# Routing of a mixture-of-experts layer: token lists scattered tile by tile inside the merge stage, slot table built with slots on partitions

## The chip, the cores and the metric

The kernel runs on one core of one Trainium2 chip. The metric is the device time of one execution in microseconds (us); lower is better. A core has five engines that run their own instruction streams and meet only at semaphores: TensorE (PE, with its weight loads shown as PEld), VectorE (DVE), ScalarE (ACT), GpSimd (POOL) and SyncE (SP). SP, POOL and ACT also issue DMAs.

## The reference

The reference is one layer of a streaming encoder, on 2048 tokens of width 1024. A token-mixing half (differential attention and a pooling mixer, merged and projected with `w_out`) is followed by a channel-mixing half: 32 experts, of which each token takes four. What the change touches is the routing between the halves:

```python
logits = (xt @ w_router) + b_router
top_v, top_i = lax.top_k(logits, TOP_K)          # 4 of 32 experts
probs = jax.nn.softmax(top_v, axis=-1)
order = jnp.argsort(top_i.reshape(-1))           # tokens grouped by expert
xs = xt[tok_s]
gu = lax.ragged_dot(xs, w_gate_up, group_sizes) + b_gate_up[eid_s]
y = lax.ragged_dot(act, w_down, group_sizes) + b_down[eid_s]
out = zeros.at[tok_s].add(y * w_s)
```

## The kernel before, in words

The kernel is a row of stages (`modulate`, `normalise`, `project`, `pool_mix`, `attend`, `branches`, `merge`, `dispatch`, `experts`, `combine`, called in that order by `build`). Each stage is a block in which every engine has its own program. At the end of a block every engine drains, the stage's semaphores are cleared, and all engines meet in a barrier; nothing of a stage begins before that.

**merge** (line 1258) loads `w_out` and splits it into two parts, and then walks over 16 tiles of 128 tokens. For tile t, POOL's `load` (lines 1295 to 1301) issues two DMAs for the tile's input; ACT's `high` (1328) and DVE's `low` (1363) split it; PE's `product` (1405) multiplies it with `w_out` (48 matmuls); ACT's and DVE's `norms` (1334 and 1367) normalise it, add the residual, and normalise again, the last instruction being line 1395; PE's `turn` (1420) transposes, ACT's `columns` (1347) copies, PE's `route` (1430) computes the 32 router logits, and DVE's `logits` (1397) adds the bias and writes them into the shared tile `g.logits`. Two buffers are kept for most tiles, so `load` of tile t waits until `norms` of tile t-2 is through (`u2_ready`, line 1298). The order of the work on an engine is written out by `pipeline` (line 1048): at step n an engine does each of its parts for tile n minus that part's lag, in the order of the list. PE's list is `[(route, 2), (product, 0), (turn, 1)]`, ACT's `[(high, 0), (columns, 2), (norms, 1)]`, DVE's `[(logits, 3), (low, 0), (norms, 1)]`. The steady steps are a hardware loop of two steps, with tile numbers in registers.

**dispatch** (line 1443) starts when all logits are there. DVE takes the top 8 and their indices of each tile (1531, 1532), makes one-hot masks of all tiles at once (1537 to 1541), and waits for two matmuls (1517, 1518) that give each token's rank within its tile and each tile's counts. From the counts it derives how many slots of 512 rows each expert needs, where each expert's rows start, and a running offset per tile (1549 to 1566); then the row of each of the 2048 x 4 (token, expert) pairs (1568 to 1571, `g.pos`). Only then does POOL scatter the token numbers: 64 indirect DMAs, one for each tile and choice, each writing 128 numbers of 4 bytes into the list `tok_d` (1505 to 1509), and wait for them to land (1510). Beside the scatters DVE builds the table of slots (expert and number of 128-row tiles of each of 47 slots) as tiles of 32 x 48 elements per partition, repeated on all partitions (1573 to 1589).

**experts** (line 1592) loops over the slots. POOL reads a slot's 512 token numbers (`gather`, 1700) and gathers the rows; SP streams the expert's weights; PE multiplies; results go to `y_d`. **combine** (line 2058) gathers each token's four rows of `y_d` by `g.pos`, weights them with `g.prob` and adds the residual.

Of the kernel before, what the change touches and what calls it, by code (L numbers as in the profile page):

```python
# [26 lines left out]
I32 = mybir.dt.int32  # L27
# [6 lines left out]
P = 128  # L34
# [1223 lines left out]
def merge(nc, a, g):  # L1258

    with ExitStack() as ctx:  # L1260
# [14 lines left out]
        rt = sb("e_rt", [P, 2, 2])  # L1275
        psm = ps("e_psm", [P, 2, 2, BANK])
# [8 lines left out]
        routed, logit, dl = sem("e_routed"), sem("e_logit"), sem("e_dl")  # L1285
        block = ctx.enter_context(nc.Block())
# [4 lines left out]
        def _(pool):  # L1291
            nc.gpsimd.dma_start(wr[:, :, :], a.w_router[0].rearrange("(k p) e -> p k e", p=P)).then_inc(small, 16)
            nc.gpsimd.dma_start(br[:, :], a.b_router.to_broadcast([P, E])).then_inc(small, 16)

            def load(t, r):
                if not early(t, 2):
# [3 lines left out]
                nc.gpsimd.dma_start(mraw[:, r], mt[:, :, ds(t * P, P)]).then_inc(min_[r], 16)  # L1300
                nc.gpsimd.dma_start(x[:, r], a.x[0][ds(t * P, P), :]).then_inc(xin[r], 16)

            pipeline(pool, [(load, 0)], NT)

        @block.sync
        def _(sp):
            for k in range(KD):
                sp.dma_start(raw[:, k], w_out[k]).then_inc(wloaded[k], 16)
            sp.dma_start(rows[:, :, :].rearrange("p n d -> p (n d)"), g.outgain_d.to_broadcast([P, 4 * D])).then_inc(rows_in, 16)

# [7 lines left out]
            for r in range(2):  # L1318
                sp.wait_ge(x1st[r], 8 * NT)
                sp.wait_ge(u2st[r], 8 * NT)  # L1320

# [36 lines left out]
        def _(dve):  # L1358
# [38 lines left out]
            def logits(t, r):  # L1397
                dve.wait_ge(routed, t + 1)
                nc.vector.tensor_tensor(g.logits[:, ds(t * E, E)], psr[:, r, 0:E], br[:, :], ALU.add).then_inc(logit, 1)

            pipeline(dve, [(logits, 3), (low, 0), (norms, 1)], NT)

        @block.tensor
        def _(pe):
# [25 lines left out]
            def route(t, r):  # L1430
                pe.wait_ge(u2t_ready, t * 2 + 2)
                if not early(t, 2):
                    pe.wait_ge(logit, t - 1)
                if early(t, 1):
                    pe.wait_ge(small, 32)
                for k in range(KD):
                    ins = nc.tensor.matmul(psr[:, r, 0:E], u2t[:, r, k, :], wr[:, k, :], start=(k == 0), stop=(k == KD - 1))
                ins.then_inc(routed, 1)

            pipeline(pe, [(route, 2), (product, 0), (turn, 1)], NT)  # L1440


def dispatch(nc, a, g):
# [3 lines left out]
    with ExitStack() as ctx:  # L1447
        sb, ps, sem = allocators(nc, ctx)
        S1 = SLOTS + 1
        C = NT * TOPK  # L1450
        iota_e = sb("d_iota_e", [P, C, E])
        iota_s = sb("d_iota_s", [P, E, S1])
        before = sb("d_before", [P, P])
        ones = sb("d_ones", [P, P])
        tokid = sb("d_tokid", [P, NT], I32)
        zeros = sb("d_zeros", [P, (SLOTS + 1) * SLOT // P], I32)
        top = sb("d_top", [P, NT, 8])
        index = sb("d_index", [P, NT, 8], U32)
        idx = sb("d_idx", [P, C])
        hot = sb("d_hot", [P, C, E])  # L1460
        mask = sb("d_mask", [P, NT, E])
        tot = sb("d_tot", [P, NT, E])
# [4 lines left out]
        run = sb("d_run", [P, NT, E])  # L1467
        prod = sb("d_prod", [P, NT, E])
        posf = sb("d_posf", [P, NT, TOPK])
        ended = sb("d_ended", [P, E, S1])  # L1470
        begun = sb("d_begun", [P, E, S1])
        slotf = sb("d_slotf", [P, 2, S1])
        cnt = sb("d_cnt", [P, S1])
        tmp4 = sb("d_tmp4", [P, NT, TOPK])
        psum1 = sb("d_psum1", [P, NT])
        psr = ps("d_psr", [P, BANK])
        psn = ps("d_psn", [P, BANK])
        consts, cleared, zeroed, dl, pl = sem("d_consts"), sem("d_clr"), sem("d_zero"), sem("d_dl"), sem("d_pl")
        masked, ranked, powers, diffs = sem("d_masked"), sem("d_ranked"), sem("d_pow"), sem("d_diff")
        placed, scattered = sem("d_placed"), sem("d_scat")  # L1480
        block = ctx.enter_context(nc.Block())

        @block.sync
        def _(sp):
            sp.wait_ge(cleared, 1)
            sp.dma_start(g.tok_d.rearrange("(p c) o -> p (c o)", p=P), zeros[:, :]).then_inc(zeroed, 16)
# [735 lines left out]
```

## Time and profile before

| what | value |
|---|---|
| time, median of 3 runs | 6452.92 us (6451.55 to 6453.91) |
| the profiled execution: its time, and the span of its trace | 6450.12 us, 6447.0 us |
| busy: PE, PEld, DVE, ACT, POOL | 5403.6, 4344.9, 3404.3, 2237.4, 644.9 us |
| merge and dispatch in the trace | from about 2676 to 2987 us, and on to 3113 us |

Times in a trace are microseconds from the start of the span, or ns where marked. A row of the timeline gives the start, the duration, the engine, the line of the kernel, the operation with its output and input tiles, and in brackets the idle time of that engine before it with what released it. A row that groups instructions gives the count, the busy time and the mean of one in ns, and the idle time before them. DMA-issuing instructions on POOL are listed with the time that POOL spent on the issue; the data lands later. `POOLq` rows are those of POOL's sequencer. Rows with "MATMUL" have modelled ends.

### The profile page before, as it was taken

How to read it: one execution, taken by the hardware profiler on the slowest of the kernel's cores; microseconds unless marked ns; L12 is line 12 of the kernel's file. 1: busy time of each engine (PE TensorE's matmuls, PEld its weight loads, DVE VectorE, ACT ScalarE, POOL GpSimd, SP SyncE). 2: the span in 40 equal slices, each digit the busy share in tenths (PEclk: the TensorE clock that was granted, in tenths of full speed). 3: DMA queues.
4: the chain of work that ended last, by engine and by line, in shares of the span. 5: the costliest groups of instructions: out<-in, count | busy, mean ns of one | idle time of the engine just before them, and what ended most of it. 6: DMA issues, size and time to landing. Idle time of an engine off the chain costs nothing. (4 is left out here: it accounts for less than half of the span.)

```text
span 6447.0 us, 85903 instructions
## 1 busy us (share of the span) xinstructions
PE 5403.6 (84%) x25755; PEld 4344.9 (67%) x25756; DVE 3404.3 (53%) x5592; ACT 2237.4 (35%) x3745; POOL 644.9 (10%) x643
## 2 busy tenths in 40 slices
PE   7699999667887869794599998999998988999970
PEld 2588988546665657673477876777776767887760
DVE  1554000256766754334355557766566586566557
ACT  1411111156766730121233335433234353233331
POOL 0000000011211100002200001100001020000004
PEclk8799999879999989896799999999999999999995
DMA  5212212245535433331355448755357596456358
GB/s 186 72 69 75 73 67 75 81 148 173 181 119 148 173 111 118 119 127 53 109 179 171 168 148 294 249 186 190 125 175 252 177 331 208 149 167 205 132 170 313
DMA packets 692346, 1009.55 MB, mean 157 GB/s; under 512 B 36416, under 2 KB 516909, under 8 KB 682195
## 3 DMA queue, kind: packets, MB, share of 16 engines
q1 hardware_dynamic: 610644, 733.47, 33.7%
q0 software_dynamic: 58208, 231.53, 11.2%
q10 hardware_dynamic: 23328, 42.48, 1.7%
q8 instruction: 87, 1.43, 0.1%
q14 instruction: 79, 0.65, 0.0%
HBM read 771.53 MB, written 235.81 MB: 156 GB/s over the span
## 5 line engine op out<-in xcount | busy, mean ns | idle before, releaser
L1830 DVE TENSOR_TENSOR x_wl<-x_raw,x_wh 128x2048 fp32r<-128x2048 f32 x444 | 1012.2, 2288 | 480.5 <-ACT x_wh L1749 480.5
L1979 PE MATMUL x_psb<-x_wh,x_xh 128*128 128x512 f32 x2592 | 1047.8, 404 | 51.9 <-DVE x_y L1890 30.2
L1982 PE MATMUL x_psb<-x_wh,x_xl 128*128 128x512 f32 x2592 | 1023.8, 395 | 0.0
L1749 ACT CAST x_wh<-x_raw 128x2048 fp32r<-128x2048 f32 x444 | 840.8, 1909 | 508.4 <-PE x_psb L1982 377.1
L1981 PE MATMUL x_psb<-x_wl,x_xh 128*128 128x512 f32 x2268 | 899.3, 397 | 0.0
L1979 PEld LDWEIGHTS x_psb<-x_wh,x_xh 128*128 128x128 f32 x2592 | 496.0, 191 | 169.2 <-DVE x_y L1890 40.3
L1982 PEld LDWEIGHTS x_psb<-x_wh,x_xl 128*128 128x128 f32 x2592 | 495.8, 191 | 106.7
L1979 PE MATMUL x_psb<-x_wh,x_ah 128*128 128x512 f32 x1296 | 531.4, 410 | 35.3 <-DVE x_al L1856 32.5
L1982 PE MATMUL x_psb<-x_wh,x_al 128*128 128x512 f32 x1296 | 517.2, 399 | 0.0
L1981 PEld LDWEIGHTS x_psb<-x_wl,x_xh 128*128 128x128 f32 x2268 | 435.6, 192 | 84.5
L955 DVE TENSOR_REDUCE t_mx<-t_pss 128x1 f32<-128x512 f32 (+3 forms) x640 | 380.8, 608 | 187.5 <-PE t_pss L1011 95.9
L593 PE MATMUL j_psz<-uth,j_wh 128*128 128x512 f32 x1152 | 449.0, 390 | 16.6 <-DVE j_wl L546 16.6
L1981 PE MATMUL x_psb<-x_wl,x_ah 128*128 128x512 f32 x1134 | 453.3, 400 | 0.0
L593 PE MATMUL j_psz<-utl,j_wh 128*128 128x512 f32 x1152 | 448.9, 390 | 0.0
L593 PE MATMUL j_psz<-uth,j_wl 128*128 128x512 f32 x1152 | 448.7, 389 | 0.0
L892 ACT ACTIVATE t_pr<-t_pss,t_negm 128x512 f32<-128x512 f32 (+3 forms) x640 | 392.2, 624 | 88.6 <-DVE t_negm L965 87.3
L1868 DVE TENSOR_TENSOR x_gu<-x_psb,x_brow 128x512 f32<-128x512 f32 x324 | 222.2, 686 | 309.5 <-PE x_psb L1986 303.2
L1775 ACT CAST x_ah<-x_pst 128x256 fp32r<-128x256 f32 x324 | 120.0, 370 | 734.8 <-PE x_pst L1970 575.5
L1007 PE MATMUL t_pss<-t_kh,t_qs 128*128 128x512 f32 (+3 forms) x640 | 288.4, 451 | 87.5 <-DVE t_qs L934 44.7
L1028 PE MATMUL t_pso<-t_v,t_at 128*128 128x128 f32 x2176 | 291.1, 290 | 69.6 <-ACT t_ost L923 68.3
L546 DVE TENSOR_TENSOR j_wl<-j_raw,j_wh 128x2048 fp32r<-128x2048 f32 x22 | 50.4, 2292 | 525.1 <-ACT j_wh L538 514.9
L1028 PEld LDWEIGHTS t_pso<-t_v,t_at 128*128 128x128 f32 x2176 | 265.5, 200 | 77.9 <-ACT t_at L914 58.2
(314 smaller groups left out, 8846.1 us busy)
## 6 DMA issues: line engine op xcount, KB each, us to landing
x_raw<-in_w_gate_up SPq DMA_DIRECT2D x592, 512.0 KB, 5.3
x_raw<-in_w_down SPq DMA_DIRECT2D x296, 512.0 KB, 4.8
y_d<-t_blank SPq DMA_DIRECT2D x8, 12288.0 KB, 57.2
y_d<-x_y ACTq DMA_DIRECT2D x162, 256.0 KB, 5.0
x_brow<-in_b_gate_up POOLq DMA_DIRECT2D x37, 1024.0 KB, 5.8
zt_d<-j_z SPq DMA_DIRECT2D x144, 256.0 KB, 2.1
wm<-in_w_mod SPq DMA_DIRECT2D x12, 2048.0 KB, 8.0
j_raw<-in_w_in POOLq DMA_DIRECT2D x22, 1024.0 KB, 6.2
```

What stands on the lines that cost most here:

```text
L593: ins = nc.tensor.matmul(out, still, moving, start=(k == 0 and j == 0), stop=(k == KD - 1 and j == 2))
L892: nc.scalar.activation(pr[:, i % 2, s, b * BANK:b * BANK + w], pss[:, seq[i, s, b] % SR, 0:w], ACT.Exp, bias=negm[:, i % 2, s:s + 1], accu ...
L955: ins = nc.vector.tensor_reduce(mx[:, s, b:b + 1], pss[:, seq[i, s, b] % SR, 0:width(i, b)], AX, ALU.max)
L1007: nc.tensor.matmul(pss[:, n % SR, 0:w], still, kh[par][:, s, c], start=True, stop=False)
L1028: ins = nc.tensor.matmul(pso[:, :], at[:, t, :], v[par][:, t, :], start=(t == 0), stop=(t == i))
L1749: nc.scalar.copy(wh[i % RAW][:, :, :], raw[:, i % RAW]).then_inc(whi, 1)
L1775: nc.scalar.copy(ah[:, 2 * c:2 * c + 2, j * P:(j + 1) * P], pst[:, 0:2 * P].rearrange("p (k t) -> p k t", k=2)).then_inc(ahi, 1)
L1830: nc.vector.tensor_tensor(wl[i % RAW][:, :, :], raw[:, i % RAW], wh[i % RAW][:, :, :].bitcast(F32), ALU.subtract).then_inc(wlo, 1)
L1868: nc.vector.tensor_tensor(gu[:, b], sums, brow[:, :, c * W:(c + 1) * W], ALU.add).then_inc(dl, 1)
L1979: nc.tensor.matmul(out, still, wk, start=(k == 0), stop=False)
L1981: nc.tensor.matmul(out, still, vk, start=False, stop=False)
L1982: ins = nc.tensor.matmul(out, low[:, k, t], wk, start=False, stop=False)
```

## The change

Ranks are counted as the tiles of `merge` go by. A running sum `g.acc` of the masks of all earlier tiles stands in the place of the totals, so a tile's rank is known without the counts of all tiles: `before @ mask + ones @ acc` on PE. The list of tokens is no longer packed by slot; each expert has a list of 2048 rows of its own in `tok_d`, so that a row's place needs no start of the expert. POOL scatters a tile's four choices six steps later (`LATE = 6`), each step doing `load(n)` and then `scatter(n - 6)`. After all tiles `dispatch` adds to `g.pos` the difference between list and slot, for `combine`. The slot table is computed with one slot on each partition (tiles of 32 elements), turned into a row by three matmuls, and has a third entry, the block of `tok_d` in which the slot's tokens lie. POOL's and DVE's programs in `merge` are written out without a hardware loop; PE's and ACT's keep theirs. The list is cleared in `merge` (256 KB by SP in place of 96 KB in `dispatch`).

```diff
@@ merge: POOL @@
+                if t >= 2:
                     pool.wait_ge(mlo, t - 1)
                     pool.wait_ge(u2_ready, t - 1)
                     pool.wait_ge(x1st[r], (t - r) * 8)
+            def scatter(t):
+                pool.wait_ge(placed, t + 1)
+                if t == 0:
+                    pool.wait_ge(zeroed, 16)
+                for k in range(TOPK):
+                    c = t * TOPK + k
+                    nc.gpsimd.indirect_dma_start(g.tok_d, bass.IndirectOffsetOnAxis(ap=g.pos[:, c:c + 1], axis=0),
+                                                 tokid[:, t:t + 1], None).then_inc(g.scattered, 16)
+            load(0, 0)
+            load(1, 1)
+            nc.gpsimd.memset(zeros[:, :], 0).then_inc(cleared, 1)
...
+            for n in range(2, NT + LATE):
+                if n < NT:
+                    load(n, n % 2)
+                if n >= LATE:
+                    scatter(n - LATE)
@@ merge: SP, after the loads of w_out and rows @@
+            sp.wait_ge(cleared, 1)
+            sp.dma_start(g.tok_d.rearrange("(p c) o -> p (c o)", p=P), zeros[:, :]).then_inc(zeroed, 16)
@@ merge: DVE @@
             def logits(t, r):
-                nc.vector.tensor_tensor(g.logits[:, ds(t * E, E)], psr[:, r, 0:E], br[:, :], ALU.add).then_inc(logit, 1)
-            pipeline(dve, [(logits, 3), (low, 0), (norms, 1)], NT)
+                nc.vector.tensor_tensor(lg[:, r], psr[:, 0, 0:E], br[:, :], ALU.add).then_inc(logit, 1)
+            def choose(t, r):
+                dve.wait_ge(logit, t + 1)
+                link(nc.vector.max(top, lg[:, r]))
+                link(nc.vector.max_index(index[:, r], top, lg[:, r]))
+                link(nc.vector.tensor_copy(idx[:, r], index[:, r, 0:TOPK]))
+                link(nc.vector.tensor_tensor(g.hot[:, t], iota_e[:, :, :], idx[:, r].to_broadcast([P, TOPK, E]), ALU.is_equal))
+                nc.vector.tensor_reduce(mask[:, r], g.hot[:, t].rearrange("p k e -> p e k"), AX, ALU.add).then_inc(masked, 1)
...
+                nc.vector.tensor_tensor(g.acc[:, 1 - r], g.acc[:, r], mask[:, r], ALU.add).then_inc(masked, 1)
+            def take_rank(t, r):
+                dve.wait_ge(ranked, t + 1)
+                nc.vector.tensor_tensor(row_at[:, r], psr[:, 1, 0:E], base_e[:, :], ALU.add).then_inc(rank_read, 1)
+            def place(t, r):
+                dve.wait_ge(rank_read, t + 1)
+                link(nc.vector.tensor_tensor(prod[:, r], g.hot[:, t], row_at[:, r].unsqueeze(1).to_broadcast([P, TOPK, E]), ALU.mult))
+                link(nc.vector.tensor_reduce(posf[:, r], prod[:, r], AX, ALU.add))
+                nc.vector.tensor_copy(g.pos[:, t * TOPK:(t + 1) * TOPK], posf[:, r]).then_inc(placed, 1)
+            stages = ((take_rank, 5), (logits, 3), (low, 0), (norms, 1), (place, 5), (choose, 3))
+            for n in range(NT + 5):
...
@@ merge: PE @@
+            def rank(t, r):
+                pe.wait_ge(masked, 2 * t + 1)
...
+                nc.tensor.matmul(at, before[:, :], mask[:, r], start=True, stop=False)
+                nc.tensor.matmul(at, ones[:, :], g.acc[:, r], start=False, stop=True).then_inc(ranked, 1)
-            pipeline(pe, [(route, 2), (product, 0), (turn, 1)], NT)
+            pipeline(pe, [(rank, 4), (route, 2), (product, 0), (turn, 1)], NT)
@@ dispatch: POOL (the 64 scatters of lines 1505 to 1509 are gone) @@
+            pool.wait_ge(g.scattered, 16 * NT * TOPK)
+            pool.sem_inc(landed, 1)
@@ dispatch: PE @@
-            nc.tensor.matmul(psr[:, :], before[:, :], flat, start=True, stop=True).then_inc(ranked, 1)
-            nc.tensor.matmul(psn[:, :], ones[:, :], flat, start=True, stop=True).then_inc(ranked, 1)
+            nc.tensor.matmul(psn[:, 0:E], ones[:, :], g.acc[:, NT % 2], start=True, stop=True).then_inc(counted, 1)
+            pe.wait_ge(listed, 1)
+            for n in range(3):
+                ins = nc.tensor.matmul(pst[0:1, n * P:(n + 1) * P], cols[:, n:n + 1], g.ident[:, :], start=True, stop=True)
+            ins.then_inc(turned, 1)
@@ dispatch: DVE (lines 1530 to 1541, 1549 to 1550 and 1563 to 1589 are replaced by) @@
+            dve.wait_ge(counted, 1)
+            link(nc.vector.tensor_copy(count[:, :], psn[:, 0:E]))
...
+            link(nc.vector.tensor_scalar(ended[:, :], cm, slot_of[:, 0:1], None, ALU.is_le))
...
+            nc.vector.tensor_tensor(cols[:, 2:3], cols[:, 2:3], slot_of[:, :], ALU.add).then_inc(listed, 1)
...
+            dve.wait_ge(turned, 1)
+            link2(nc.vector.tensor_copy(g.table[0:1, :].rearrange("p (n s) -> p n s", n=3),
+                                        pst[0:1, 0:3 * P].rearrange("p (n s) -> p n s", n=3)[:, :, 0:S1]))
+            dve.wait_ge(landed, 1)
+            link2(nc.vector.tensor_tensor(moved[:, :, :], hot, last[:, :].unsqueeze(1).to_broadcast([P, NT * TOPK, E]), ALU.mult))
+            link2(nc.vector.tensor_reduce(posf[:, :], moved[:, :, :], AX, ALU.add))
+            link2(nc.vector.tensor_tensor(g.pos[:, :], g.pos[:, :], posf[:, :], ALU.add))
@@ experts: POOL @@
+        def part(eng, s):
+            return eng.value_load(g.table[0:1, ds(s + 2 * (SLOTS + 1), 1)], min_val=0, max_val=E * MAXB - 1)
-                    nc.gpsimd.dma_start(tok[:, :], tokv[ds(s, 1)].rearrange("s p j -> p (s j)")).then_inc(tokin, 16)
+                    nc.gpsimd.dma_start(tok[:, :], tokv[ds(part(pool, s), 1)].rearrange("s p j -> p (s j)")).then_inc(tokin, 16)
```

## Rows read from the trace of the kernel before

**Rows 1.** Stretches: length, busy us of PE, PEld, DVE, ACT, POOL; clock; DMA

```profile
2721.00:2960.00 239.00, 215.69 (x987) 178.39 (x986) 96.64 (x137) 63.57 (x124) 20.20 (x28) 0.89 0.35 121
2987.00:3020.00 33.00, 3.75 (x4) 1.17 (x4) 26.35 (x97) 1.54 (x2) 4.94 (x8) 0.55 0.01 3
3020.00:3105.00 85.00, 0.00 (x0) 0.00 (x0) 13.99 (x14) 0.00 (x0) 65.18 (x64) 0.50 0.02 1
```

**Rows 2.** Scatters on POOL: count, busy and mean, idle before; issue to landing

```profile
L1508 POOL DMA_INDIRECT tok_d<-d_tokid,pos x64 | 65.4, 1021 | 46.3 <-DVE pos L1571 27.1 <-issue 19.2
DMA to landing us min/median/max: 2.1/3.6/8.0
```

**Rows 3.** Timeline of dispatch: its ends, and the first scatters beside DVE

```profile
2987.70 0.20 DVE L1531 MAX8 d_top<-logits 128x8 f32<-128x32 f32 x1 [0.96 <-PEq L131]
...
3019.33 0.20 DVE L1571 CAST pos<-d_posf 128x64 int32<-128x64 f32 x1
3019.44 1.75 DVE L1573 TENSOR_TENSOR d_ended<-d_iota_s,d_cum 128x1536 f32<-128x1536 f32 x1
3019.82 2.33 POOL L1508 DMA_INDIRECT tok_d<-d_tokid,pos  x1 [27.06 <-DVE pos L1571]
3021.22 1.76 DVE L1574 TENSOR_TENSOR d_begun<-d_iota_s,d_start 128x1536 f32<-128x1536 f32 x1
3022.45 1.40 POOL L1508 DMA_INDIRECT tok_d<-d_tokid,pos  x1 [0.30 <-issue]
...
3103.42 0.97 POOL L1508 DMA_INDIRECT tok_d<-d_tokid,pos  x1 [0.30 <-issue]
3113.76 1.28 ACT L1746 ACT_TABLE_LOAD   x1 [117.11 <-PEq L131]
```

**Rows 4.** POOL's sequencer draining at the end of dispatch, merge and experts (lines 1447, 1260, 1594)

```profile
L1447 POOLq DRAIN  x1: 5283/5283/5283, 3106.9 to 3106.9; - x1
L1260 POOLq DRAIN  x1: 6450/6450/6450, 2948.4 to 2948.4; - x1
L1594 POOLq DRAIN  x1: 6359/6359/6359, 6207.9 to 6207.9; - x1
```

**Rows 5.** Timeline of one steady merge tile, without the matmuls of product

```profile
2825.47 1.23 DVE L1395 TENSOR_TENSOR e_u<-e_u,e_rows 128x1024 f32<-128x1024 f32 x1
2827.49 0.89 POOL L1300 DMA_DIRECT2D e_mraw<-mt_d  x1 [15.27 <-DVE e_u L1395]
2832.63 1.04 ACT L1332 CAST e_mh<-e_mraw 128x1024 fp32r<-128x1024 f32 x1 [8.70 <-DMA e_mraw<-mt_d]
2833.58 0.58 ACT L1352 COPY e_u2t<-e_pst 128x512 f32<-128x512 f32 x1
2833.70 1.22 DVE L1365 TENSOR_TENSOR e_ml<-e_mraw,e_mh 128x1024 fp32r<-128x1024 f32 x1 [6.90 <-ACT e_mh L1332]
```

**Rows 6.** Timeline of merge's last tile: end of norms, router product

```profile
2978.97 1.22 DVE L1395 TENSOR_TENSOR e_u<-e_u,e_rows 128x1024 f32<-128x1024 f32 x1
2982.89 3.62 PE L1437 MATMUL e_psr<-e_wr,e_u2t 128*128 128x32 f32 x16 [0.68 <-ACT e_u2t L1352]
```

**Rows 7.** Groups on DVE in dispatch, by shape

```profile
L1565 DVE TENSOR_TENSOR d_run<-d_run,d_tot 128x32 f32<-128x32 f32 x15 | 2.9, 192 | 0.5
L1570 DVE TENSOR_REDUCE d_posf<-d_prod 128x16 f32<-128x512 f32 x4 | 2.7, 687 | 0.1
L1537 DVE TENSOR_TENSOR d_hot<-d_iota_e,d_idx 128x2048 f32<-128x2048 f32 x1 | 2.3, 2292 | 0.0
```

**Rows 8.** Waits in merge, 2721 to 2980 us (who waited for whom: total, times, longest)

```profile
ACT e_mh L1332 <- DMA e_mraw<-mt_d: 113.8, 13, 9.2
PE e_psr L1437 <- ACT e_u2t L1352: 24.0, 15, 4.5
```

**Rows 9.** Start of experts: value loads of POOL, and ACT's second weight piece

```profile
L1641 POOLq TENSOR_LOAD <-table x3: 295/308/525, 3112.9 to 3123.2; - x3
3136.35 1.90 ACT L1749 CAST x_wh<-x_raw 128x2048 fp32r<-128x2048 f32 x1 [6.66 <-DMA x_raw<-in_w_gate_up]
```

More of the change, by code:

```diff
@@ L1275, in merge @@
         rt = sb("e_rt", [P, 2, 2])
+        iota_e = sb("e_iota", [P, TOPK, E])
+        base_e = sb("e_base", [P, E])
+        before = sb("e_before", [P, P])
+        ones = sb("e_ones", [P, P])
+        tokid = sb("e_tokid", [P, NT], I32)
+        zeros = sb("e_zeros", [P, E * T // P], I32)
+        lg = sb("e_lg", [P, 2, E])
+        index = sb("e_index", [P, 2, 8], U32)
+        idx = sb("e_idx", [P, 2, TOPK])
+        mask = sb("e_mask", [P, 2, E])
+        row_at = sb("e_rowat", [P, 2, E])
+        prod = sb("e_prod", [P, 2, TOPK, E])
+        posf = sb("e_posf", [P, 2, TOPK])
         psm = ps("e_psm", [P, 2, 2, BANK])
@@ L1403, in _ @@
+            stages = ((take_rank, 5), (logits, 3), (low, 0), (norms, 1), (place, 5), (choose, 3))
+            for n in range(NT + 5):
+                for fn, lag in stages:
+                    if 0 <= n - lag < NT:
+                        fn(n - lag, (n - lag) % 2)
         @block.tensor
@@ L1449, in dispatch @@
         S1 = SLOTS + 1
[L1450 to L1453, printed above, removed]
+        slot_of = sb("d_slot", [P, 1])
+        first_of = sb("d_first", [P, E])
         ones = sb("d_ones", [P, P])
[L1455 to L1462, printed above, removed]
         count = sb("d_count", [P, E])
@@ L1568, in _ @@
-            for k in range(TOPK):
-                link(nc.vector.tensor_tensor(prod[:, :, :], h4[:, :, k, :], run[:, :, :], ALU.mult))
-                link(nc.vector.tensor_reduce(posf[:, :, k], prod[:, :, :], AX, ALU.add))
-            nc.vector.tensor_copy(g.pos[:, :], posf[:, :, :].rearrange("p t k -> p (t k)")).then_inc(placed, 1)
-            link(nc.vector.tensor_tensor(ended[:, :, :], iota_s[:, :, :], cm.to_broadcast([P, E, S1]), ALU.is_ge))
-            link(nc.vector.tensor_tensor(begun[:, :, :], iota_s[:, :, :], start[:, :].to_broadcast([P, E, S1]), ALU.is_ge))
@@ L1580, in _ @@
+            link(nc.vector.tensor_scalar(sel[:, :], start[:, :], slot_of[:, 0:1], None, ALU.is_le))
+            link(nc.vector.tensor_tensor(sel[:, :], sel[:, :], ended[:, :], ALU.subtract))
+            link(nc.vector.tensor_reduce(cols[:, 0:1], ended[:, :], AX, ALU.add))
+            link(nc.vector.tensor_scalar(cols[:, 0:1], cols[:, 0:1], float(E - 1), None, ALU.min))
+            link(nc.vector.scalar_tensor_tensor(out=last[:, :], in0=start[:, :], scalar=float(SLOT), in1=count[:, :],
                                                 op0=ALU.mult, op1=ALU.add))
-            link(nc.vector.tensor_tensor(begun[:, :, :], begun[:, :, :], count[:, :].to_broadcast([P, E, S1]), ALU.mult))
@@ L1589, in _ @@
-            link(nc.vector.tensor_copy(g.table[:, :], slotf[:, :, :].rearrange("p n s -> p (n s)")))
+                link(nc.vector.scalar_tensor_tensor(out=cols[:, 1:2], in0=cnt[:, :], scalar=float(j * P),
+                                                    in1=cols[:, 1:2], op0=ALU.is_gt, op1=ALU.add))
+            link(nc.vector.tensor_tensor(part[:, :], first_of[:, :], start[:, :], ALU.subtract))
+            link(nc.vector.tensor_scalar(last[:, :], part[:, :], -float(SLOT), None, ALU.mult))
```

157 lines of the change are left out of this document (80 added, 77 removed).

## The prediction

> **What bounds the kernel now.** Most of the span is `experts`, whose work this change leaves alone; so I first ask which stretch holds what the change touches. The busy times by stretch [rows 1] show it. During steady `merge` PE is busy for 215.69 of 239 us. In the 33 us after 2987 only DVE works (26.35 us), and in the next 85 us only POOL does anything that lasts (65.18 us, in 64 instructions); PE is idle and its clock at its lower level (0.50, 1.2 GHz). So `dispatch` is a serial stretch, first DVE, then POOL. The groups and the timeline give its steps [rows 2, 3]: DVE's first instruction at 2987.70, the row numbers at 3019.33 + 0.20 = 3019.53, 64 scatters from 3019.82 to 3103.42 + 0.97 = 3104.39, and the first instruction of `experts`, ACT's table load, at 3113.76. From first to first that is 126.1 us: 31.8 for DVE, 0.3 to start, 84.6 for the scatters, and 9.4 for landing, POOL's drain and the barrier, the drain alone taking 5.28 us from 3106.9 [rows 4].
>
> Next, what `merge` has room for. In one tile [rows 5] the last instruction of `norms` ends at 2826.70, POOL starts the next load at 2827.49, ACT gets its data at 2832.63, copies the columns from 2833.58, and DVE's `low` runs from 2833.70. ACT waits for that load in 13 of 14 tiles (113.8 us), and PE waits for ACT's copy 15 times, 24.0 us in all [rows 8]. 239 us for 14 tiles are 17.1 us each, of which PE idles 23.3 / 14 = 1.7 [rows 1]. So a chain through the load and PE itself bind almost equally. DVE (96.64 of 239) and POOL (20.20) have room.
>
> **What goes.** The 126.1 us.
>
> **What comes to merge, while it is steady.** POOL: four scatters for each tile. Alone, one costs 0.97 + 0.30 = 1.27 us from start to start [rows 3], so 5.1 us; with the two loads that is about 6.6 of 17.1 us. A scatter follows `load(n)` in POOL's order, and `place` of its tile stands on DVE right after the `norms` which that load waits for, so the scatters start when the load has been issued and end some 9 us before the next load may go. Cover: POOL's wait for `norms`; without it each tile would be 5.1 us longer.
>
> DVE: ten short instructions more per tile (one for the rank, three in `place`, six in `choose`, where the search for the indices issues two), at 0.19 + 0.03 us each [rows 7], some 2.4 us. They lie between `norms` and `low`, where DVE idles for 6.90 us [rows 5].
>
> PE: two matmuls of 32 columns, four records; at the lower clock 3.62 / 16 = 0.23 us each [rows 6], so 0.9 us, half of it at the higher level. `rank` waits for a mask that DVE has about 2.3 us after `norms`. Queued behind it are `route` and `product`, but `route` waits for ACT's copy, 6.9 us after `norms` at the earliest [rows 5]. Where PE is late instead, the mask is old, and `rank` fills the 1.6 us per tile in which PE waits for that copy [rows 8]. Zero, with 0.9 us x 14 = 13 us as the upper end if that cover is gone.
>
> The written-out loop: POOL's load starts 0.79 us after `norms` with the tile number in registers [rows 5]; the first scatter, whose operands are constants, started 0.29 us after the instruction it waited for [rows 3]. That is 0.5 us on the load's chain, 7 us over 14 tiles at most. PE has only 1.7 us of idle time per tile and runs at mixed clocks, so most of it turns into a wait for PE. I take -2, between -7 and 0. How the longer straight programs are fetched no row shows; I take nothing, between -2 and +4.
>
> POOL's constants and SP's clearing of 256 KB go beside the load of `w_out`, behind it on its queue and long before the first scatter: zero.
>
> **What comes at the end of merge.** `norms` of tile 15 end at 2978.97 + 1.22 = 2980.19 [rows 6]. Only then comes `place` of tile 11, so five tiles, 20 scatters, are left. `place` takes some 0.8 us and POOL 0.3 to start: 2981.3. 20 x 1.27 = 25.4 gives 3006.7. The rest keeps up: `route` of tile 15 ended at 2986.51 [rows 6], and even with `rank` before and after it, `choose` and `place`, tile 15 is placed by about 2992, ten us before POOL comes to it. Then POOL drains. After `dispatch` that took 5.28 us when everything had landed, after `experts` 6.36, and in `merge`, behind loads, 6.45 [rows 4]; I take 5.5 from the last issue, so 3012.2, between 3.6 - 1.0 = 2.6 (landing alone, rows 2) and 7.8 (landing and drain one after the other, as at 3104.39 to 3112.2). With 0.8 us for the barrier `dispatch` begins at 3013.0.
>
> **The new dispatch.** About 1.8 us until the counts are there (four short POOL instructions, one matmul at the lower clock). Then 30 short DVE instructions at 0.225 us [rows 7]: 6.75. Three matmuls with the identity (six records of 128 columns, an estimate of 1.6 from the 0.23 of 32 columns, with hand-over 1.9), beside which the three instructions on the probabilities run. The copy of the table 0.25. Then the shift of the row numbers: a product over 2048 elements, 2.29, a sum over as many, four times 0.687 less overhead, 2.5, and a short one, 0.25 [rows 7]. Together 15.75, between 14 and 19. The scatters have landed by then, and POOL's second drain (5 to 6 us from the start) ends before DVE does. From the end of POOL's drain to ACT's first instruction were 3113.76 - 3112.18 = 1.6 us; with DVE's own drain 1.8. ACT would start at 3013.0 + 15.75 + 1.8 = 3030.5 in place of 3113.76: **83.2 us earlier**.
>
> **Experts.** One value load more for each slot, 0.31 us and a few register instructions [rows 9], ahead of the read of the token numbers. At the first slot ACT waits for weights until 3136.35 [rows 9], long after the gathers; zero there. For later slots I take zero too, with an upper end of 37 x 0.1 = 4 us if gathers came late.
>
> **The sum.** 6450.1 - 83.2 - 2 = 6364.9 us, against the profiled execution's own 6450.12 (span 6447.0). The median of the runs is 2.8 us above that execution, so I expect **6367 us** as a median, 1.3% faster.
>
> **A lock between DVE and POOL.** The first scatter took 2.33 us and the second 1.40, and each ended 0.9 to 1.0 us after a long DVE product had ended (3021.19 to 3022.15, and 3022.98 to 3023.85) [rows 3]: they were held until it was through. The two products took 1.75 and 1.76 us, so DVE was not seen to be held.
>
> The Trainium skill says in "SBUF — State Buffer", section "Who interferes with whom", that a DVE instruction with two SBUF inputs and a GpSimd instruction that reads SBUF shut each other out, and that whichever comes first keeps the port to its end. The trace agrees for one direction (0.96 us after the product's end); for the other no row here shows it.
>
> **Rivals.** (1) DVE is held by scatters in steady `merge`. `low` then starts up to 0.97 us late. It ends at 2834.92 without that, while PE is still at `route` until about 2833.58 + 2 x 0.58 + 3.62 / 2 = 2836.5 [rows 5, 6], which leaves 1.6 us. If that cover fails, 9 tiles x 0.97 = 9 us, together with two held `choose` instructions: 6376 to 6382. It is what the rule of the Trainium skill cited above ("SBUF — State Buffer") would bring here. (2) The scatters of the tail are all as slow as the first one, 2.63 us from start to start: 20 x 1.36 = 27 us, 6394. Against it: DVE's instructions there are 0.2 us, not 1.75. (3) The scatters do not run beside `merge`, because the row numbers come late and most of the 64 are left over: 44 x 1.27 = 56 us, 6423. Against it: the order of the stages on DVE, as above. (4) **Slower than before.** POOL's queue is in order, and loads 7 to 15 stand behind scatters. Scatters that held the loads up would stretch the tile. It costs nothing until four scatters take more than about 14.5 us, 3.6 each; to eat 85 us over nine tiles they must be 9.5 us late each, so some 6 us per scatter: 6460 and more. The longest issue in any row is 2.33 us, and the landing of one up to 8.0 [rows 2], which is for it only if loads are queued behind such landings.
>
> **How the numbers follow.** The sum as worked out 0.78 (6356 to 6378, from the ends of merge, drain and dispatch), rival 1 0.10, rival 2 0.06, rival 3 0.02, rival 4 0.03, and 0.01 for no change. The range leaves out rivals 3 and 4 and the edge of rival 2, and reaches a little below the sum's lower end for a written-out loop that pays in full: 6354 to 6388. A measurement of this kernel can tell about 0.2%, 13 us. Faster by more than that 0.96, within it 0.01, slower 0.03.
>
> **What would show it.** Right: scatters in the `merge` rows in groups of four, some 17 us apart; a tail of 20 after the last `norms`; from there to ACT's table load some 50 us (133.6 before); steady tiles at 16.9 us. Wrong: a load that starts more than 1 us after `norms`; `low` that waits for something other than ACT; scatters at 2 us and more in the tail; POOL's drain above 8 us; PE waiting in `experts` for gathered rows.

## The result and the profile after

The changed kernel took 6385.58 us as a median (6383.93 to 6387.78, 4 runs), the kernel before beside it 6452.24 (6449.58 to 6453.91, 4 runs): a ratio of 0.9901, 95% interval 0.9889 to 0.9914 (the quotient of the two medians is 0.9897). It is faster by 66.7 us where 85.9 were forecast. The ratio applied to 6452.92 gives 6389 us, just above the range of 6354 to 6388; the median itself lies in the range, near its upper end, but, as the trace shows, not by the way that was forecast.

The profiled execution has a span of 6384.4 us, 62.6 less than before. By stretches, each from one event of the trace to the next:

| stretch | before | after | change | forecast |
|---|---|---|---|---|
| to merge's first load | 2676.65 | 2675.49 | -1.2 | 0 |
| merge's first load to the end of the last `norms` | 303.54 | 313.43 | +9.9 | -2 |
| end of `norms` to ACT's first instruction of experts | 133.57 | 53.59 | -80.0 | -83.2 |
| experts, to combine's first gather | 3169.91 | 3178.62 | +8.7 | 0 |
| combine | 163.33 | 163.27 | -0.1 | 0 |

The windows of after: steady merge, the tail of scatters, the drain, and the new dispatch. The columns are those of [rows 1].

```profile
2740.00:2979.00 239.00, 217.69 (x1020) 182.55 (x1019) 118.32 (x266) 60.24 (x117) 62.58 (x70) 0.89 0.38 116
2988.92:3015.16 26.24, 8.30 (x36) 7.69 (x36) 8.41 (x42) 1.17 (x2) 19.44 (x20) 0.50 0.07 20
3015.16:3025.78 10.62, 0.00 (x0) 0.00 (x0) 0.00 (x1) 0.04 (x1) 0.04 (x1) 0.50 0.00 0
3025.78:3042.51 16.73, 2.08 (x8) 1.09 (x8) 11.49 (x38) 1.50 (x2) 0.65 (x4) 0.50 0.00 0
```

Of the 64 scatters 44 run in steady merge; 20 are left, as forecast, and take 26.24 us (26.5 forecast). The third line is a hole in which nothing works, 10.62 us where 6.3 were forecast. Its two ends in the timeline:

```profile
2987.69 1.23 DVE L1444 TENSOR_TENSOR e_u<-e_u,e_rows 128x1024 f32<-128x1024 f32 x1
...
2989.92 0.96 POOL L1328 DMA_INDIRECT tok_d<-e_tokid,pos  x1 [14.13 <-DVE pos L1487]
...
3014.19 0.97 POOL L1328 DMA_INDIRECT tok_d<-e_tokid,pos  x1 [0.30 <-issue]
3025.74 0.20 POOL L1579 MEMSET d_ones<- 128x128 f32 x1 [10.59 <-SPq L1549]
...
3040.51 0.22 DVE L1661 TENSOR_TENSOR pos<-pos,d_posf 128x64 int32<-128x64 int32 x1
3042.51 1.28 ACT L1821 ACT_TABLE_LOAD   x1 [15.22 <-PEq L131]
```

What ends the hole is POOL's drain, which answers to [rows 4]. The row of POOL's sequencer follows: the sequencer comes to the drain at 3000.8, while POOL still has scatters to issue, and leaves it 23.97 us later, at 3024.77, 9.6 us after the last issue.

```profile
L1260 POOLq DRAIN  x1: 23971/23971/23971, 3000.8 to 3000.8; - x1
```

The other loss lies in merge. The waits of after from 2740 to 2979 us answer to [rows 8]:

```profile
ACT e_mh L1381 <- DMA e_mraw<-mt_d: 122.7, 13, 13.3
POOL e_mraw L1319 <- DVE e_u L1444: 105.3, 8, 17.0
...
POOL e_mraw L1319 <- DMA x_d<-e_x: 49.5, 4, 14.9
...
PE e_psr L1529 <- ACT e_u2t L1401: 21.3, 13, 6.7
```

The third line is new. In four tiles POOL's load does not start when `norms` is through but when the store of the tile two before has landed: `load` waits for `x1st` too, since it writes into the buffer `x` which that store reads. One such tile in the timeline (the answer to [rows 5]):

```profile
2804.00 0.33 SPq L1361 DMA_DIRECT2D x_d<-e_x  x1
...
2806.99 1.23 DVE L1444 TENSOR_TENSOR e_u<-e_u,e_rows 128x1024 f32<-128x1024 f32 x1
...
2808.24 0.33 SPq L1363 DMA_DIRECT2D u_d<-e_u  x1
...
2813.86 0.95 POOL L1319 DMA_DIRECT2D e_mraw<-mt_d  x1 [14.91 <-DMA x_d<-e_x]
...
2818.73 1.04 ACT L1381 CAST e_mh<-e_mraw 128x1024 fp32r<-128x1024 f32 x1 [13.30 <-DMA e_mraw<-mt_d]
2819.61 0.96 POOL L1328 DMA_INDIRECT tok_d<-e_tokid,pos  x1 [0.30 <-issue]
2819.81 1.23 DVE L1414 TENSOR_TENSOR e_ml<-e_mraw,e_mh 128x1024 fp32r<-128x1024 f32 x1 [9.10 <-ACT e_mh L1381]
```

`norms` ends at 2808.22 and POOL starts the load 5.64 us later (0.79 before). SP had issued the store at 2804.00, and the answer on DMAs for that instant says how long it took to land:

```profile
x_d<-e_x SPq DMA_DIRECT2D x1, 512.0 KB, 9.3
```

2804.00 + 9.3 = 2813.3. The store is issued 4.24 us before the one that `norms` releases, so a landing of up to about 4.2 us is hidden, and each microsecond above it delays the load. In the kernel before every one of these stores landed in 2.6 us, in after in up to 9.3 (its lines, then after's):

```profile
L1313 SPq DMA_DIRECT2D x_d<-e_x x14: 332/332/344, 2753.8 to 2976.0; - x14
DMA to landing us min/median/max: 2.6/2.6/2.6
```

```profile
L1361 SPq DMA_DIRECT2D x_d<-e_x x14: 332/332/344, 2753.2 to 2984.7; - x14
DMA to landing us min/median/max: 2.6/3.5/9.3
```

Those above 4.2 in the tiles with scatters are 9.3, 7.5, 6.3, 4.8 and 4.3: together 11.2 us too much, about the 11.9 by which merge missed its forecast. That suggests that the scatters, whose issue takes 0.97 us each as forecast, are under way far longer than that. The trace of after gives no landing for its scatters, but that of e13_padded (below; its lists lie 8 KB apart too) does, and so does that of e10_both (10 KB apart, with other edits). In this order:

```profile
L1328 POOL DMA_INDIRECT tok_d<-e_tokid,pos x64: 967/971/1070, 2796.4 to 3009.8; - x64
DMA to landing us min/median/max: 3.0/6.0/12.2
```

```profile
L1330 POOL DMA_INDIRECT tok_d<-e_tokid,pos x64: 962/967/1594, 2753.9 to 2973.3; - x64
DMA to landing us min/median/max: 2.1/3.4/7.0
```

The median landing is 6.0 us at 8 KB, against 3.4 at 10 KB and 3.6 for the packed lists of before [rows 2].

### The profile page after: what moved, and what is told of

Read it like the earlier page. It is cut to its first block and busy times, and to the rows that moved or that the text cites. A ratio compares the mean times of both kernels' runs of the same rounds, so it can differ in the third digit from the quotient of the medians.

```text
span 6384.4 us, 86169 instructions
## 1 busy us (share of the span) xinstructions
PE 5418.9 (85%) x25823; PEld 4356.5 (68%) x25824; DVE 3411.5 (53%) x5696; ACT 2237.1 (35%) x3745; POOL 643.8 (10%) x648
## 3 DMA queue, kind: packets, MB, share of 16 engines
q0 software_dynamic: 58208, 231.53, 11.2%
## 5 line engine op out<-in xcount | busy, mean ns | idle before, releaser
L2054 PEld LDWEIGHTS x_psb<-x_wh,x_ah 128*128 128x128 f32 x1296 | 251.6, 194 | 97.3 <-DVE x_al L1931 43.3
```

Source lines behind the costliest of these rows:

```text
L2054: nc.tensor.matmul(out, still, wk, start=(k == 0), stop=False)
```

## Experiments

The three misses are merge, the drain and experts. Theories for the first two: **pitch** (the 32 lists lie 2048 rows x 4 bytes = 8 KB apart, and writes at such a distance are slow), **backlog** (any 4-byte scatters are in the way), **engines** (not the scatters, but DVE's and PE's additions lengthen the tile). All stretches are in one table, in us; "store" is the range of the landing of the x stores in tiles with scatters, "hole" goes from the last scatter's issue to dispatch's first DVE instruction:

| kernel | store | merge | tail | hole | `norms` to experts | experts | span |
|---|---|---|---|---|---|---|---|
| after (8 KB) | 2.6 to 9.3 | 313.43 | 26.24 | 10.62 | 53.59 | 3178.62 | 6384.4 |
| e1_pitch (10 KB) | 2.6 to 3.3 | 303.88 | 26.23 | 6.39 | 49.36 | 3175.78 | 6372.1 |
| e2_split (8 KB) | 2.6 to 8.1 | 303.82 | 26.20 | 9.34 | 52.27 | 3178.69 | 6376.1 |
| e3_scatters_last (8 KB) | - | 304.03 | 51.70 | 10.74 | 79.17 | 3179.20 | 6398.4 |
| e13_padded (8 KB) | 2.6 to 6.6 | 306.68 | 26.26 | 9.23 | 52.22 | 3178.65 | 6379.0 |
| e9_pitch16 (16 KB) | 2.6 to 5.0 | 301.35 | 26.22 | 9.10 | 52.06 | 3174.75 | 6368.8 |
| e14_pitch12 (12 KB) | 2.6 to 2.7 | 304.38 | 26.22 | 6.39 | 49.35 | 3174.72 | 6373.3 |
| e11_pitch_timed (10 KB) | 2.6 to 2.7 | 303.85 | 26.22 | 6.39 | 49.34 | 3178.40 | 6374.8 |
| e7_early_load (10 KB) | 2.6 to 7.2 | 280.48 | 26.21 | 7.54 | 50.47 | 3172.24 | 6350.6 |
| e8_short_lags (10 KB) | 2.6 | 301.25 | 16.17 | 6.78 | 39.67 | 3180.78 | 6371.0 |
| e10_both (10 KB) | 2.6 to 5.9 | 280.99 | 16.19 | 6.15 | 39.07 | 3174.07 | 6337.0 |

**The distance of the lists.**

```diff
+PITCH = T + SLOT
...
-            nc.gpsimd.iota(base_e[:, :], [[T, E]], base=0, channel_multiplier=0,
+            nc.gpsimd.iota(base_e[:, :], [[PITCH, E]], base=0, channel_multiplier=0,
...
-            link(nc.gpsimd.iota(first_of[:, :], [[MAXB, E]], base=0, channel_multiplier=0,
+            link(nc.gpsimd.iota(first_of[:, :], [[PITCH // SLOT, E]], base=0, channel_multiplier=0,
...
-        g.tok_d = dram("tok_d", [E * T, 1], I32)
+        g.tok_d = dram("tok_d", [E * PITCH, 1], I32)
```

> The kernel after, with the 32 lists 10 KB apart in memory (2560 rows) instead of 8 KB. From merge's first load to the end of the last tile's norms it is 303.5 us before and 313.4 us after. If the lists' power-of-two distance makes the scatters' 4-byte writes land slowly (theory pitch), the x stores land in 2.6 us again in every tile and that stretch falls to about 303 us, the whole to about 6376. If any 4-byte scatters are in the way whatever their addresses (theory backlog), or if DVE's and PE's additions lengthen the tile (theory engines), it stays at 311 to 315 and the whole at 6384 to 6389.

The distance is the one number that changed (the lines left out size what depends on it), and both losses went: merge 313.43 to 303.88, the hole 10.62 to 6.39 (the forecast was 6.3). The whole took 6373.65 us in one run. The waits of e1_pitch from 2740 to 2979 us, the line on the store gone, and the landing of its x stores:

```profile
POOL e_mraw L1320 <- DVE e_u L1445: 144.8, 12, 17.2
ACT e_mh L1382 <- DMA e_mraw<-mt_d: 113.0, 13, 9.2
```

```profile
L1362 SPq DMA_DIRECT2D x_d<-e_x x15: 332/332/344, 2739.9 to 2981.0; - x15
DMA to landing us min/median/max: 2.6/2.6/3.3
```

So with this order of the loads the scatters as such are not in the way; backlog and engines fall.

**The wait alone.** POOL's wait for the store is put between the two loads:

```diff
                     pool.wait_ge(u2_ready, t - 1)
-                    pool.wait_ge(x1st[r], (t - r) * 8)
                 nc.gpsimd.dma_start(mraw[:, r], mt[:, :, t * P:(t + 1) * P]).then_inc(min_[r], 16)
+                if t >= 2:
+                    pool.wait_ge(x1st[r], (t - r) * 8)
                 nc.gpsimd.dma_start(x[:, r], a.x[0][t * P:(t + 1) * P, :]).then_inc(xin[r], 16)
```

> The kernel after, with POOL waiting for the x store between its two loads of a tile instead of ahead of both: the merge input's load is issued right after norms, only x's load waits for the store. Theories pitch and backlog (both: POOL's load waits for a store that scatters hold up): the delays of four loads (5.1, 3.3, 2.2 and 0.2 us beyond the usual 0.54) go, and the stretch falls from 313.4 to about 302 to 304 us, the whole to about 6375. Theory engines: 311 to 315, no change.

Merge went to 303.82 although stores still took up to 8.1 us, and the hole stayed at 9.34. This separates the two: in merge the slow landings cost only through that wait, in the drain directly. One run took 6377.67 us.

**No scatters in steady merge.**

```diff
-            for n in range(2, NT + LATE):
-                if n < NT:
-                    load(n, n % 2)
-                if n >= LATE:
-                    scatter(n - LATE)
+            for n in range(2, NT):
+                load(n, n % 2)
+            for n in range(NT):
+                scatter(n)
```

> The kernel after, with all 64 scatters issued after the last load; DVE's and PE's additions to the tile stay. Theories pitch and backlog: the stretch falls to about 302 us (303.5 before, less up to 2 for the written-out loop). Theory engines: it stays near 313. Both: behind it come about 2 + 64 x 1.27 = 83 us of scatters, so the whole is some 6425 to 6445.

Merge took 304.03 us: DVE's and PE's additions cost nothing there. The whole was forecast too high (6400.55 in one run): the last load waits only for `norms` two tiles before the end, so scatters begin at 2945, some 32 us before the last `norms` ends, and 51.7 us of them follow it, not 83.

**Distance or place.** e13 keeps 8 KB in an array of e1's length; e9 and e14 put `2 * T` (16 KB) and `T + 2 * SLOT` (12 KB) for `PITCH` in e1_pitch.

```diff
-        g.tok_d = dram("tok_d", [E * T, 1], I32)
+        g.tok_d = dram("tok_d", [E * (T + SLOT), 1], I32)
...
-            sp.dma_start(g.tok_d.rearrange("(p c) o -> p (c o)", p=P), zeros[:, :]).then_inc(zeroed, 16)
+            sp.dma_start(g.tok_d[0:E * T].rearrange("(p c) o -> p (c o)", p=P), zeros[:, :]).then_inc(zeroed, 16)
```

> The kernel after with its lists 8 KB apart as they are, in an array as long as e1_pitch's (320 KB, the last 64 KB unused), so that all that stands behind it in memory is placed as there. Theory pitch: x stores of 6 us and more in some tiles, merge's stretch 309 us or more, last issue to dispatch 9 us or more, as in the kernel after. If the placing of the arrays was the remedy in e1_pitch: all x stores near 2.6 us, 303 to 304, and 6 to 7.

> The kernel after with the lists 16 KB apart (4096 rows) instead of 8 KB. If a power-of-two distance is what makes the scatters land slowly (theory pitch), the x stores take 3 to 9 us again in the tiles with scatters, merge's stretch is 311 us or more (313.4 at 8 KB, 303.9 at 10 KB), and from the last issue to dispatch it takes 9 us or more (10.6 at 8 KB, 6.4 at 10 KB). If a larger array or other addresses as such were the remedy: 303 to 304 and 6 to 7.

> The kernel after with the lists 12 KB apart (3072 rows). Measured so far: at 10 KB all x stores 2.6 to 3.3 us and 6.4 us from the last issue to dispatch; at 8 KB up to 9.3 and 10.6; at 16 KB up to 5.0 and 9.1. If distances that are no power of two are all good: 2.6 to 3.3 and 6 to 7. If it goes by how large a power of two divides the distance (2 KB in 10 KB, 4 KB in 12 KB): in between, stores up to 4 us and 7 to 9.

The landings of the x stores of e13_padded, e9_pitch16 and e14_pitch12, one after the other:

```profile
L1361 SPq DMA_DIRECT2D x_d<-e_x x14: 332/332/344, 2755.2 to 2980.3; - x14
DMA to landing us min/median/max: 2.6/3.1/6.6
```

```profile
L1362 SPq DMA_DIRECT2D x_d<-e_x x14: 332/332/344, 2755.7 to 2974.8; - x14
DMA to landing us min/median/max: 2.6/2.6/5.0
```

```profile
L1362 SPq DMA_DIRECT2D x_d<-e_x x15: 332/332/345, 2740.4 to 2981.2; - x15
DMA to landing us min/median/max: 2.6/2.6/2.7
```

8 and 16 KB are slow, 10 and 12 KB are not, and 8 KB stays slow in the longer array (hole 9.23). So here it goes by the distance, and not by the length of the array; that 12 KB is a multiple of 4 KB does no harm. Not as expected: merge lost only about 3 us in e13_padded (309 or more expected) and nothing in e9_pitch16 (311 expected; kernels without slow stores lie between 301.25 and 304.38). The 4.2 us explain it: e13_padded has 6.6, 5.9 and 5.0 above that bound, 4.9 us in all, e9_pitch16 only 5.0 and 4.3. Why 16 KB harms the stores less than 8 KB, and why 8 KB costs more in one placing than in the other, stays open.

**Timed.** e11_pitch_timed is e1_pitch again.

> The kernel e1_pitch, timed. The change measured 66.7 us faster (ratio 0.9901). If the slow landings cost the 9.6 us in merge and the 4.2 us in the drain that its trace shows, this one is some 80 us faster, a ratio of 0.9870 to 0.9885, near the prediction's 6367 / 6453 = 0.9867. If the loss lay in experts (8.7 us from profile to profile), the ratio stays at 0.990.

6377.16 us against 6449.78 (4 and 9 runs): ratio 0.9889, interval 0.9874 to 0.9904. That is just above what was expected (0.9870 to 0.9885); the interval excludes 0.9870, but neither 0.9885 nor 0.990. It also overlaps the interval of the kernel after (0.9889 to 0.9914), so the times alone do not show what the pad gains; the stretches of the traces do. The trace has the way from merge's first load to experts 83.9 us shorter than before (70.1 in after), but the whole gained 72.6; in its profile experts are 8.5 us longer than before, and merge begins 2.2 us later.

**Experts.** Its program has one new thing, the value load of the block of the tokens. It was put into the kernel before (e4, timed as e16), left out with only the longer table kept (e6, the control), left out of e1_pitch (e5), and moved ahead of POOL's waits (e15).

```diff
+        def part(eng, s):
+            return eng.value_load(g.table[0:1, ds(s + 2 * (SLOTS + 1), 1)], min_val=0, max_val=SLOTS)
...
-                    nc.gpsimd.dma_start(tok[:, :], tokv[ds(s, 1)].rearrange("s p j -> p (s j)")).then_inc(tokin, 16)
+                    nc.gpsimd.dma_start(tok[:, :], tokv[ds(part(pool, s), 1)].rearrange("s p j -> p (s j)")).then_inc(tokin, 16)
```

e4 and the control e6 both write the table's third part (first diff); e5 and e15 (second and third) are edits of e1_pitch:

```diff
-            link(nc.vector.tensor_copy(g.table[:, :], slotf[:, :, :].rearrange("p n s -> p (n s)")))
+            link(nc.vector.tensor_copy(g.table[:, :2 * S1], slotf[:, :, :].rearrange("p n s -> p (n s)")))
+            link(nc.vector.tensor_copy(g.table[:, 2 * S1:], iota_s[:, 0, :]))
```

```diff
-                    nc.gpsimd.dma_start(tok[:, :], tokv[ds(part(pool, s), 1)].rearrange("s p j -> p (s j)")).then_inc(tokin, 16)
+                    nc.gpsimd.dma_start(tok[:, :], tokv[ds(s, 1)].rearrange("s p j -> p (s j)")).then_inc(tokin, 16)
```

```diff
                     e = expert(pool, s + 1)
+                    at = part(pool, s + 1)
...
-                    gather(s + 1, after)
+                    gather(s + 1, after, at)
```

> The kernel before, with one more value load for each slot (a third part of the table holds the slot's own number, and the read of the token numbers takes its block from there). From ACT's first instruction of experts to combine's first gather it is 3169.9 us before and 3178.6 after. If the value load ahead of the token read costs the 8.7 us (theory value load): about 3178, the whole 6459 to 6462. If they come from the clock granted in some slots or from the lists' place in memory: 3168 to 3172, the whole 6450 to 6454.

> The kernel e1_pitch (lists 10 KB apart), in which POOL takes the block of a slot's token numbers from the loop's counter, as before the change, with no value load; so most slots work on other tokens than they should, and the output is not the reference's. From ACT's first instruction of experts to combine's first gather: 3169.9 us before, 3175.8 to 3179.2 in the three kernels with the change, 3181.7 in the kernel before with the value load added. Theory value load: 3168 to 3172. Theory scatter of the clock, or the lists' place in memory: 3175 to 3182 as in the others.

> The control of e4_before_part: the kernel before with the longer table written (one DVE instruction more in dispatch), and no value load. Theory value load: experts 3168 to 3172 and the time equal to the kernel before within 3 us. If experts vary by some 10 us from one program to the next whatever is in them (theory program): anywhere in 3170 to 3182.

> The kernel e1_pitch with the block of the next slot's tokens loaded from the table together with the expert's number, ahead of POOL's waits. Experts took 3169.9, 3172.5 and 3176.2 us in the three profiles without the value load (before, e6, e12) and 3172.2 to 3181.7 in the ten with it (mean 3177.4). If the load's place behind the waits costs: 3170 to 3174, and some 5 us less than e1_pitch's 6377 as a median. If experts vary by program and execution: 3172 to 3182, and no difference that can be told.

> The kernel e4_before_part, timed beside the kernel before. Theory value load: 5 to 9 us slower, a ratio of 1.0008 to 1.0014, beyond the 1.0011 that the control e6 without the load showed, so 1.0015 or more, and experts near 3180 again. Theory program or execution: 0.999 to 1.0012, and experts anywhere from 3170 to 3182.

| kernel | value load | experts | time | ratio, interval |
|---|---|---|---|---|
| before | no | 3169.91 | | |
| e6_before_table | no | 3172.49 | 6458.81 | 1.0011, 1.0002 to 1.0021 |
| e12_before_early | no | 3176.21 | 6434.33 (1 run) | |
| e5_no_part | no | 3191.02 | 6380.11 | 0.9880, 0.9864 to 0.9897 |
| e4_before_part | yes | 3181.72 | 6461.88 (1 run) | |
| e16_before_part_timed | yes | 3178.65 | 6457.98 | 1.0009, 1.0000 to 1.0018 |
| e15_part_ahead | yes, ahead | 3179.22 | 6371.35 | 0.9878, 0.9863 to 0.9893 |

e4 looked like a proof (+11.8 us), and the control takes it away: with the longer table and no value load the kernel became slower by as much (6.1 us) as with both (6.1). e5, without the load, had the longest experts of all, though on other tokens. Moving the load brought nothing that can be told: the median of e15 is 5.8 us below that of e11_pitch_timed, but the intervals of their ratios overlap, and experts were no shorter. The kernel before itself ran from 6443.76 to 6459.93 us in 13 runs beside e6. So the value load is not shown to cost anything; the 14 profiles with it (3172.2 to 3181.7, mean 3177.5) lie on the whole above the three without it on the right tokens (3169.9 to 3176.2, mean 3172.9), but they overlap.

The windows of experts in before and in after show where the 8.7 us lie (columns as in [rows 1]):

```profile
3113.76:6283.67 3169.91, 2911.57 (x12960) 2365.65 (x12960) 1945.91 (x2911) 1172.40 (x1256) 281.85 (x260) 0.96 0.58 192
3042.51:6221.13 3178.62, 2918.77 (x12960) 2368.17 (x12960) 1946.22 (x2911) 1172.28 (x1256) 283.82 (x260) 0.96 0.57 192
```

The same 12960 matmul records keep PE busy 7.2 us longer, and PE's idle time grows by only 1.5 us. Of the 4.6 us between the two means, too, 3.8 are PE's busy time (2916.7 against 2912.9) and 0.9 its idle time (260.8 against 260.0). A late token read would make PE wait, so it accounts for little of it. Why the same matmuls take longer in one profile than in another stays open; the granted clock, 0.96 or 0.97 in the views of all these kernels, is given too coarsely to tell.

**A version that beats both.** Two edits on e1_pitch: the merge input is loaded as soon as `low` has read the buffer (e7), and the routing follows `norms` two tiles closer (e8).

```diff
                     pool.wait_ge(mlo, t - 1)
-                    pool.wait_ge(u2_ready, t - 1)
-                    pool.wait_ge(x1st[r], (t - r) * 8)
                 nc.gpsimd.dma_start(mraw[:, r], mt[:, :, t * P:(t + 1) * P]).then_inc(min_[r], 16)
+                if t >= 2:
+                    pool.wait_ge(u2_ready, t - 1)
+                    pool.wait_ge(x1st[r], (t - r) * 8)
```

```diff
-        LATE = 6
+        LATE = 4
...
-            stages = ((take_rank, 5), (logits, 3), (low, 0), (norms, 1), (place, 5), (choose, 3))
-            for n in range(NT + 5):
+            stages = ((low, 0), (norms, 1), (take_rank, 3), (place, 3), (logits, 2), (choose, 2))
+            for n in range(NT + 3):
...
-            pipeline(pe, [(rank, 4), (route, 2), (product, 0), (turn, 1)], NT)
+            pipeline(pe, [(rank, 3), (route, 2), (product, 0), (turn, 1)], NT)
```

> The kernel e1_pitch, with POOL loading the merge input as soon as low of two tiles ago has read the buffer, and waiting for norms and the store only ahead of x's load. The load leaves the chain of a tile; ACT's wait for it (113.8 us before) goes. If load chain and PE bind almost equally, as the prediction has it, the stretch from merge's first load to the end of the last norms falls by no more than 14 x 0.7 = 10 us from 303.9, to 294 at the least; if PE's own order binds alone, it stays at 303 to 304.

> The kernel e1_pitch with the routing two tiles closer behind norms (logits and choose at lag 2, rank and place at lag 3, scatters at lag 4). 12 scatters are left after the last norms in place of 20, the last four waiting for the last tile's place: from the end of norms to the last issue about 16.5 us in place of 26.2, to ACT's first instruction of experts about 39.5 in place of 49.4. Steady merge within 2 us of 303.9; if DVE's or PE's additions bind once they stand closer, 308 and more.

> The kernel e1_pitch with both e7_early_load and e8_short_lags. If the two gains add: merge's stretch 278 to 283 us, from the end of norms to the last issue 16 to 17, to ACT's first instruction of experts about 40; the whole some 33 us below e1_pitch, about 6340 against 6452 for the kernel before, a ratio of 0.982 to 0.984. If routing that stands closer behind norms meets a merge that PE alone bounds, merge is 285 or more and the ratio 0.985.

> The kernel before with e7's early load alone, none of the change. If the load chain bound merge before the change too, the stretch falls from 303.5 to about 280 us and the whole by some 23 us. If it binds only with the change's additions in the tile, it falls by 5 us or less.

e8 did what was expected in its stretches (tail 16.17, to experts 39.67; merge 301.25, a little less than the 2 us looked for), but its one run, 6374.21 us, was no faster than e1_pitch's 6373.65: experts were 5.0 us longer. e7 gave 23.4 us in merge where 10 was the bound, and in the kernel before the same edit gives 20.6 (merge 282.90, 6434.33 us in one run). So the chain through the load bound merge before the change too, by far more than PE did. The waits of e7_early_load from 2740 to 2965 us:

```profile
ACT e_u2t L1403 <- PE e_pst L1520: 99.1, 14, 8.5
POOL e_x L1322 <- DVE e_u L1446: 98.0, 9, 14.9
...
ACT e_mh L1383 <- DMA e_mraw<-mt_d: 12.0, 7, 4.7
```

ACT's wait for the load fell from 113.0 us in e1_pitch to 12.0, and ACT now waits for PE's transposes. In this kernel some scatters come just behind DVE's `low`:

```profile
2840.46 1.21 DVE L1416 TENSOR_TENSOR e_ml<-e_mraw,e_mh 128x1024 fp32r<-128x1024 f32 x1
2840.50 2.05 POOL L1330 DMA_INDIRECT tok_d<-e_tokid,pos  x1 [0.30 <-issue]
```

The scatter takes 2.05 us and ends 0.88 us after `low`: it is held, as the first scatters of before were [rows 3]. One thing stays open: although the lists are 10 KB apart, some x stores again took up to 7.2 us in e7_early_load and 5.9 in e10_both, while with the early load and no scatters (e12_before_early) none took over 2.6. Behind the early load only x's load waits for them, and merge did not suffer visibly. Both edits together (e10_both) add up: 6338.60 us against 6449.78, ratio 0.9826, interval 0.9813 to 0.9840.

## Why the prediction was wrong, point by point

- **Steady merge, forecast -2, measured +9.9.** The failed step is "the scatters start when the load has been issued and end some 9 us before the next load may go". It counts POOL's issue alone. The scatters did leave POOL in time, but they had not landed when SP's store came (at 8 KB a landing took up to 12.2 us, in e13_padded), the store then took up to 9.3 us in place of 2.6, and POOL's load waits for that store. The prediction named `u2_ready` as the load's condition and passed over `x1st`, which stands in the next line. Rival 4 had the place, loads held up behind landings, but priced it at some nine times what came, and had the loads themselves behind the landings; here it was a store that came behind them, and the loads waited for the store. Two of the prediction's own signs of being wrong appeared: a load 5.64 us after `norms`, and a drain above 8 us. Of the 11.9 us between forecast and measurement, e1_pitch and e2_split took back 9.6. The rest is the -2 put down for the written-out loop: without slow stores merge took 301.25 to 304.38 us, 303.54 before, so no run shows that gain clear of the spread.
- **POOL's drain, 5.5 taken, bounds 2.6 to 7.8; measured 9.6** (3015.16 to 3024.77). Mis-sized for the same reason: the bounds came from landings of packed lists. At 10 KB the hole is 6.39 against 6.3 forecast, so the term was right for lists that land fast.
- **Experts, zero to 4, measured +8.7** between two profiles. The term was for late gathers, which would show as idle time of PE; that grew by 1.5 us. The other 7.2 are PE's busy time for the same matmuls, for which the prediction had no term; their cause is open. In the kernel before, the control without the value load became slower by as much as the kernel with it (6.1 us).
- **"A chain through the load and PE itself bind almost equally"** was wrong: taking the load out of the chain gave 20.6 us in the kernel before. PE's idle 1.7 us per tile were not all of its slack: the granted clock of steady merge is 0.92 in e7_early_load and in e12_before_early against 0.89 in [rows 1], so with fewer waits its busy time shrank as well (in e12_before_early from 2721 to 2940 us, 991 matmul records took 207.91 us, 987 took 215.69 in [rows 1]).
- **Right:** the tail of 20 scatters at 1.27 us (26.24 against 26.5); dispatch, 14.95 us against 15.75, and 1.78 from there to ACT against 1.8; the cover of DVE's and PE's additions (e3_scatters_last) and of POOL's issues (e1_pitch). Rival 1, DVE held by scatters, did not come: `low` at 2819.81 comes while a scatter is being issued (2819.61, 0.96 us), and still starts 0.04 us after ACT's copy has ended (0.03 in [rows 5]) and takes 1.23 us against 1.22. By the rule of the Trainium skill in "SBUF — State Buffer", section "Who interferes with whom", the two shut each other out. The trace agrees where DVE's product came first (the scatter of 2.05 us in e7_early_load, and [rows 3]) and differs here, where the scatter came first. Rivals 2 and 3 are out by the tail.
- **The sum:** 85.9 forecast, 66.7 measured. Of the 19.2 us missing, merge is 11.9 and the hole 4.3, and tail and dispatch give 1.1 back; the remaining 4.1 are of the size by which experts vary from profile to profile.

## What to carry to other kernels

Of a DMA that is moved beside other work, ask for its landing and not only for its issue: list every semaphore that the next transfer waits for, each with its own slack (here 4.2 us for the store), and what else is on the DMA engines at that time. Lists or buckets of a power-of-two length put scattered small writes at a power-of-two distance, which was slow here at 8 and 16 KB; the pad of 2 KB that mended it was one constant. And before a few microseconds are ascribed to an instruction, run the control that has everything but that instruction.

## What the runs showed of the hardware

In these runs the landing of scattered 4-byte writes went by the distance of the lists that they go to: at 8 and 16 KB the x stores issued behind them took up to 9.3 and 5.0 us and the hole after the last issue 10.62 and 9.10 us; at 10 and 12 KB 3.3 and 2.7 us, and 6.39 us both times (with the loads of the kernel after; with the early load 10 KB did not keep all stores short). The Trainium skill says in "DMA: Bandwidth & Descriptors", section "Latency and other measured facts", that copies of large rows lose bandwidth when the rows lie at large powers of two in memory (full rate at 512 KiB, half at 4 MiB) and that a pad of 4 KiB restores it. The runs agree on the pad, here 2 KB (10 against 8 KB). They differ in the distance: for scattered small writes 8 KB was already slow. As the cause the Trainium skill infers there, without having verified it, that memory channels are hit unevenly; no run here shows it.
